# The last two expert units of a two-block transformer kernel, and the final norm behind them, regrouped by token tile

## The chip, the cores and the metric

One core of one Trainium2 chip runs the whole program. The metric is device time in microseconds of one execution, the median of several runs. The profile is of one further execution, with its own time. Below, PE is TensorE, DVE is VectorE, ACT is ScalarE, POOL is GpSimd and SP is SyncE.

## The reference, cut to what matters

The computation is two transformer layers followed by a third block whose feed-forward part (`peer_ffn`) mixes 16384 experts, and a last norm. 256 tokens, width 2048, all fp32. Only the end of it is touched:

```python
def chunk(args):
    hc, ec, gc = args
    a = jnp.einsum('cd,ced->ce', hc, w_u[ec]).astype(F32)
    coef = (gc * jax.nn.gelu(a)).astype(dt)
    return jnp.einsum('ce,ced->cd', coef, w_v[ec])
...
x = x + gate2 * peer_ffn(h2, peer_w_q[l], peer_sub_keys[l], peer_u[l], peer_v[l])
return rmsnorm(x, g_norm_final)
```

with `rmsnorm(x, g) = x * rsqrt(mean(x*x) + 1e-6) * g` along each token's 2048 values.

## The kernel before, in words

The kernel doesn't gather experts: it computes all 16384 for all 256 tokens. Weights come as a stream of 1 MB units (128 partitions x 2048 fp32), four to a group, into a ring of four slots (`ring`, `R = 4`), loaded by SP. The 16384 experts are cut into four parts (`PARTS`), each with 32 up units (`U0` to `U3`) and 32 down units (`V0` to `V3`). The last part, `V3`, is the end of the matmul work.

Each fp32 operand is split in two, a high part (`wh`, a copy rounded to fp32r, by ACT) and the rest (`wl`, ring minus `wh`, by DVE). A down unit multiplies 128 experts' coefficients (`stage_h` and `stage_l`, 128 x 256 tokens, split in the same manner) by 128 x 2048 weights in three passes (high x high, high x low, low x high). The results for 2 token tiles (t = 0, 1) of 128 tokens and 4 column blocks (d) of 512 lie in the 8 banks of PSUM (`ps`), bank 4t + d, and are summed there over the 32 units. So a unit is 2 x 3 x 4 = 24 matmuls of 128x128 by 128x512.

`wh`, `wl`, `stage_h` and `stage_l` have two halves, used in turn (c % 2). ACT may write a half only when PE has finished the unit before the last one (`act.wait_ge(unit_done, ...)` in `high`), and makes the weight's high part and then the stage's (`high_v`); DVE makes both low parts behind it (`low_v`) and signals `lo_done`, on which PE's `split` waits. The order of the work on each engine is written out by hand; nothing is reordered.

In the last group of V3, units c = 0, 1, 2 go by `down`, one after another (all of tile 0, then all of tile 1 in each). The last, c = 3, goes by `down_last` (L945 to L957) bank by bank in the order tile 0, d = 0 to 3, tile 1, d = 0 to 3, three matmuls each, and signals `y_ready` after each bank.

Behind that stands the tail, here called that:

1. DVE (L2697 to L2705): for tile 0, four times y = ps x gate2row into SBUF (`ysum[1]`), and POOL (L1675 to L1678) adds y to X. For tile 1, DVE does both, y and then X + y.
2. ACT (L1512 to L1516): the squares of each of the eight 512-wide blocks of X, each with its row sum into `ypart` (`fss_done`).
3. POOL (L1679, L1680, `group_squares` and `rsqrt`): when all eight sums are there, it adds the four sums of both tiles in two steps (L1544, L1546), forms mean + eps (L1532), and takes the power -0.5 of both (L1534), `frs_done`.
4. DVE multiplies the second half of tile 1 by `gfin` while this goes on (L2709), and then scales the three other halves of 1024 columns by the root and `gfin` (L2713, three instructions); ACT scales the second half of tile 1 by the root (L1519).
5. SP (L456 to L463) stores the four halves, 512 KB each, and waits for all four to land.

`hhl` (128 x 16 x 2 x 256) held the operand of the up units and is free by V3.

Of the kernel before, what the change touches and what calls it, by code (L numbers as in the profile page):

```python
# [23 lines left out]
P = 128  # L24
# [10 lines left out]
T = SEQ // P  # L35
# [154 lines left out]
def block(nc, stream, ada, cond, small, const1, const2, decays, keys, nbr_bias, g_post, g_final, x, out):  # L190
# [5 lines left out]
    def sem(name):  # L196
        return ctx.enter_context(nc.semaphore(name))

    with ctx:
# [138 lines left out]
        keyT = area(6144, 16, KEYS, buf=flat[1])  # L338
        gate2row = side
        gfin = area(0, DM, buf=flat[0])  # L340

        ysum = [area(4096, T, DM, buf=flat[i]) for i in range(2)]
        ysum2 = [area(HH + (KD + i * 8) * SEQ, T, DM // 2) for i in range(2)]
# [73 lines left out]
        y_used, y_bank, y_gate = sem("y_used"), sem("y_bank"), sem("y_gate")  # L417
        gfin_ready = sem("gfin_ready")
        frs_done, fss_done, out_done = sem("frs_done"), sem("fss_done"), sem("out_done")
        fin_ready, fin_scaled = sem("fin_ready"), sem("fin_scaled")  # L420
        y_ready, y_weighted = sem("y_ready"), sem("y_weighted")
        half_ready, half_copied = sem("half_ready"), sem("half_copied")
        x_first, x_second, x_gained = sem("x_first"), sem("x_second"), sem("x_gained")
# [13 lines left out]
        @blk.sync  # L437
        def _(sp):
            sp.dma_start(ring[:, 0, :], stream[0]).then_inc(w_ready[0], 16)
            sp.dma_start(SM[:, :], small).then_inc(small_ready, 16)  # L440
            sp.dma_start(X[:, 0, :], x[0, 0:P, :]).then_inc(x_load[0], 16)
            for half in range(2):
                cols = slice(half * (DM // 2), (half + 1) * (DM // 2))
                sp.dma_start(X[:, 1, cols], x[0, P:2 * P, cols]).then_inc(x_load[1 + half], 16)
            sp.dma_start(crow, cond.rearrange("p (a b) -> p a b", a=2)).then_inc(cond_ready, 16)
            for s in range(1, R):
                sp.dma_start(ring[:, s, :], stream[s]).then_inc(w_ready[s], 16)
            with sp.Fori(1, GROUPS) as g:
                for s in range(R):

                    sp.wait_ge(lo_done, g * R + (s + 1 - R))
                    sp.dma_start(ring[:, s, :], stream[g * R + s]).then_inc(w_ready[s], 16)

            sp.wait_ge(unit_done, G_OF["V3"] * R)
            sp.dma_start(gfin, g_final).then_inc(gfin_ready, 16)
            for j, (t, half) in enumerate(((0, 0), (1, 1), (0, 1), (1, 0))):  # L456
                cols = slice(half * (DM // 2), (half + 1) * (DM // 2))
                if j == 1:
                    sp.wait_ge(fin_scaled, 1)
                else:  # L460
                    sp.wait_ge(fin_ready, max(j, 1))
                sp.dma_start(out[0, t * P:(t + 1) * P, cols], X[:, t, cols]).then_inc(out_done, 16)
            sp.wait_ge(out_done, 16 * 4)  # L463

# [2 lines left out]
        def _(pe):  # L467
# [465 lines left out]
            def down_quarter(q):  # L933

                pe.wait_ge(g_used, (q + 1) * PART)
                pe.wait_ge(fm_free, N_U + min(q + 2, PARTS) * PART + R)
                g0 = G_OF[f"V{q}"]
                for c in range(R):
                    down(g0, c, c == 0, False, q == PARTS - 1 and c == 0)
                with pe.Fori(g0 + 1, g0 + PART_G - 1) as g:  # L940
                    for c in range(R):
                        down(g, c, False, False)
                for c in range(R - 1):
                    down(g0 + PART_G - 1, c, False, False)
                ends = q == PARTS - 1  # L945
                down_last(g0 + PART_G - 1, [(t, d) for t in range(T) for d in range(4)] if ends else BANK_ORDER, ends)

            def down_last(g, order, ends):

                split(g, R - 1)  # L950
                b = (R - 1) % 2
                for n, (t, d) in enumerate(order):
                    tok = slice(t * P, (t + 1) * P)
                    for j, (lhs, rhs) in enumerate(((stage_h, wh), (stage_h, wl), (stage_l, wh))):
                        last = mm(ps[:, 4 * t + d, :], lhs[:, b, tok], rhs[:, b, d * 512:(d + 1) * 512],
                                  start=False, stop=j == 2, skip_group_check=True)
# [90 lines left out]
        def _(act):  # L1047
# [438 lines left out]
            def down_quarter(q):  # L1486
                g0 = G_OF[f"V{q}"]
                with act.Fori(g0, g0 + PART_G - 1) as g:
                    down_slots(g, q)
                g = g0 + PART_G - 1  # L1490
                for c in range(R - 1):
                    high_v(g, c + 1, q)
                if q < PARTS - 2:
                    high(g + 1, 0).then_inc(hi_done, 1)

# [16 lines left out]
            for t in range(T):  # L1512
                for p in range(4):
                    cols = slice(p * 512, (p + 1) * 512)
                    act.wait_ge(x_second if t else x_first, p + 1)
                    f(squares[:, t, cols], X[:, t, cols], ACT.Square, accum_out=ypart[:, t, p:p + 1]).then_inc(fss_done, 1)  # L1516
            act.wait_ge(x_gained, 1)
            act.wait_ge(frs_done, 1)
            f(X[:, 1, DM // 2:], X[:, 1, DM // 2:], ACT.Copy, scale=rstd2[:, 1:2]).then_inc(fin_scaled, 1)  # L1519


        @blk.gpsimd
        def _(pool):
# [151 lines left out]
            for p in range(4):  # L1675
                cols = slice(p * 512, (p + 1) * 512)
                pool.wait_ge(y_weighted, p + 1)
                pl.tensor_tensor(X[:, 0, cols], X[:, 0, cols], ysum[1][:, 0, cols], ALU.add).then_inc(x_first, 1)  # L1678
            pool.wait_ge(fss_done, 4 * T)  # L1679
            group_squares(frs_done)  # L1680


        @blk.vector
        def _(dve):
# [977 lines left out]
            def down_quarter(q):  # L2662
# [7 lines left out]
                with dve.Fori(g0 + pieces, g0 + PART_G - 1) as g:  # L2670
                    for c in range(R):
                        low_v(g + (c + 1) // R, (c + 1) % R, q)
                for c in range(R - 1):
                    low_v(g0 + PART_G - 1, c + 1, q)
                if q < PARTS - 2:
                    first_batch(q + 1)
                    low(g0 + PART_G, 0).then_inc(lo_done, 1)
# [20 lines left out]
            for t in range(T):  # L2698
                for p in range(4):
                    w = block_of(p)  # L2700
                    dve.wait_ge(y_ready, 14 + 4 * t + p + 1)
                    tt(y[:, t, w], ps[:, 4 * t + p, :], gate2row[:, w], ALU.mult).then_inc(y_weighted, 1)  # L2702
                    if t:
                        dve.wait_ge(y_weighted, 4 + p + 1)
                        tt(X[:, 1, w], X[:, 1, w], y[:, 1, w], ALU.add).then_inc(x_second, 1)  # L2705
            dve.wait_ge(gfin_ready, 16)
            dve.wait_ge(fss_done, 4 * T)
            halves_of = [slice(0, DM // 2), slice(DM // 2, DM)]
            tt(X[:, 1, halves_of[1]], X[:, 1, halves_of[1]], gfin[:, halves_of[1]], ALU.mult).then_inc(x_gained, 1)  # L2709
            dve.wait_ge(frs_done, 1)  # L2710
            for t, half in ((0, 0), (0, 1), (1, 0)):
                w = halves_of[half]
                stt(X[:, t, w], X[:, t, w], rstd2[:, t:t + 1], gfin[:, w], ALU.mult, ALU.mult).then_inc(fin_ready, 1)  # L2713


# [177 lines left out]
```

## Time and profile before

| what | value |
|---|---|
| median of 3 runs | 2991.68 us (2991.61 to 2996.24) |
| the profiled execution | 2991.31 us |
| its span, first to last instruction | 2989.6 us |
| mean granted TensorE clock | 0.99 |
| PE busy | 2922.0 us, 98% of the span |
| DVE busy | 2142.3 us, 72% |
| ACT busy | 1304.0 us, 44% |
| POOL busy | 313.7 us, 10% |
| DMA, mean | 208 GB/s |
| end of the last matmul | 2973.2 us |

Each row of a timeline below has the start in us from the beginning of the span, the length in us, the engine, the line of the kernel, the operation, what it writes and reads, and how many instructions are merged in the row. The trace names a tile by its buffer: `act` is y (`ysum[1]`), `gfin` or the squares, `aring` is `gate2row`, `stat` holds POOL's sums and roots. A bracket tells how long the engine had been idle and what released it. `PE` is the matmuls, whose ends are modelled and overlap: the distance from one start to the next is what one costs. DVE's instructions overlap by some 0.08 us too. SPq is the queue of SP's DMA issues. The granted clock is 1.0 at 2.4 GHz and 0.5 at 1.2 GHz.

### The profile page before, as it was taken

What the parts mean: (1) busy time and instruction counts of PE and PEld (TensorE: products, weight loads), DVE (VectorE), ACT (ScalarE), POOL (GpSimd) and SP (SyncE); (2) the same over time, 40 slices, a digit from 0 to 9 for tenths busy, and PEclk for the clock granted to TensorE, in tenths of its full rate; (3) what the DMA queues carried; (4) which work ended last, traced back from release to release, by engine and by line L of the source; (5) the groups of instructions that cost most, each with busy time, mean ns of one, the idle gap of its engine ahead of it and who ended that gap; (6) DMA issues with size and microseconds to landing.
All of it is one profiled execution on the core that took longest, in us unless ns stands there. A gap on an engine that the chain in (4) does not pass through costs nothing.

```text
span 2989.6 us, 43346 instructions
## 1 busy us (share of the span) xinstructions
PE 2922.0 (98%) x15984; PEld 2476.0 (83%) x15984; DVE 2142.3 (72%) x2847; ACT 1304.0 (44%) x1655; POOL 313.7 (10%) x345
## 2 busy tenths in 40 slices
PE   7999999999999999999999999999999999999997
PEld 6888788888788888888888888888888888877886
DVE  6687776686776767677479688547884478888745
ACT  5343444443544333454345444444444444444443
POOL 1011020011021001010077300000000000000001
PEclk9999999999999999899999999999999999999999
DMA  8857477766567877246544455555545554455553
GB/s 320 291 215 273 160 261 258 266 246 235 189 237 268 289 280 256 96 167 225 185 157 179 171 182 181 184 190 190 182 172 191 189 193 173 180 177 176 191 189 138
DMA packets 99608, 620.53 MB, mean 208 GB/s; under 512 B 11056, under 2 KB 11184, under 8 KB 37040
## 3 DMA queue, kind: packets, MB, share of 16 engines
q1 hardware_dynamic: 70560, 509.88, 47.8%
q0 software_dynamic: 28944, 109.26, 10.1%
q8 instruction: 67, 1.10, 0.2%
q14 instruction: 37, 0.30, 0.0%
HBM read 616.99 MB, written 2.10 MB: 207 GB/s over the span
## 4 chain that ended last, share of the span: by engine, by line
PE 91%; DVE 5%; ACT 2%; POOL 1%; issue 1%; DMA 0%; DVEq 0%; SPq 0%; POOLq 0%; ACTq 0%
PE ps L539 28%; PE ps L501 18%; PE ps L929 17%; PE ps L541 14%; PE ps L981 5%; PE ps L893 1%; DVE wl L1764 1%; PE ps L700 1%; ACT wh L1049 1%; ACT BIG L1049 1%; POOL wl L1673 1%; PE ps L768 1%; DVE BIG L2225 1%; PE ps L624 0%; PE ps L744 0%
## 5 line engine op out<-in xcount | busy, mean ns | idle before, releaser
L1049 ACT ACTIVATE wh<-ring 128x2048 fp32r<-128x2048 f32 (+1 forms) x499 | 896.2, 1802 | 1338.0 <-PE ps L541 702.2
L1764 DVE TENSOR_TENSOR wl<-ring,wh 128x2048 fp32r<-128x2048 f32 (+1 forms) x434 | 988.3, 2277 | 623.0 <-ACT wh L1049 356.0
L539 PE MATMUL ps<-hhl,wh 128*128 128x512 f32 x3712 | 1316.8, 399 | 12.4 <-DVE wl L2408 3.3
L541 PE MATMUL ps<-hhl,wl 128*128 128x256 f32 x3712 | 1039.9, 280 | 0.0
L539 PEld LDWEIGHTS ps<-hhl,wh 128*128 128x128 f32 x3712 | 698.6, 188 | 176.9 <-issue 11.4
L541 PEld LDWEIGHTS ps<-hhl,wl 128*128 128x128 f32 x3712 | 702.6, 189 | 0.0
L501 PE MATMUL ps<-wh,hhl 128*128 128x512 f32 (+1 forms) x1728 | 528.7, 386 | 2.5 <-issue 1.2
L501 PEld LDWEIGHTS ps<-wh,hhl 128*128 128x128 f32 x1728 | 322.5, 188 | 71.0 <-DVE wl L1764 7.3
L501 PE MATMUL ps<-wl,hhl 128*128 128x512 f32 (+1 forms) x864 | 332.2, 384 | 0.0
L1780 DVE SCALAR_TENSOR_TENSOR aring<-aring,BIG 128x1024 f32<-128x1024 f32 x192 | 232.8, 1219 | 22.6 <-DMA aring<-in_ada 20.9
L929 PE MATMUL ps<-wh,stage_h 128*128 128x512 f32 x744 | 199.1, 389 | 1.9 <-issue 1.9
L929 PE MATMUL ps<-wl,stage_h 128*128 128x512 f32 x744 | 198.9, 389 | 0.0
L929 PE MATMUL ps<-wh,stage_l 128*128 128x512 f32 x744 | 198.8, 389 | 0.0
L1557 POOL DMA_DIRECT2D aring<-in_ada x192 | 102.5, 534 | 881.2 <-DVE aring L1780 863.5
L501 PEld LDWEIGHTS ps<-wl,hhl 128*128 128x128 f32 x864 | 162.8, 188 | 30.3
L1049 ACT ACTIVATE BIG<-ps 128x1024 f32<-128x1024 f32 (+4 forms) x171 | 99.7, 590 | 165.3 <-PE ps L501 87.1
L929 PEld LDWEIGHTS ps<-wh,stage_h 128*128 128x128 f32 x744 | 139.4, 188 | 31.6 <-issue 2.5
L929 PEld LDWEIGHTS ps<-wl,stage_h 128*128 128x128 f32 x744 | 139.7, 188 | 29.0
L929 PEld LDWEIGHTS ps<-wh,stage_l 128*128 128x128 f32 x744 | 139.7, 188 | 28.9
L1673 POOL TENSOR_TENSOR wl<-ring,wh 128x1024 fp32r<-128x1024 f32 x54 | 136.1, 2543 | 155.2 <-ACT wh L1049 153.9
L1678 POOL TENSOR_TENSOR X<-X,act 128x512 f32<-128x512 f32 x4 | 5.5, 1408 | 1280.1 <-DVE act L2702 1280.1
L981 PE MATMUL ps<-wh,pairs 128*128 128x512 f32 x480 | 136.1, 395 | 0.6 <-DVE pairs L2578 0.6
(284 smaller groups left out, 2492.3 us busy)
## 6 DMA issues: line engine op xcount, KB each, us to landing
ring<-in_stream SPq DMA_DIRECT2D x480, 1024.0 KB, 4.8
aring<-in_ada POOLq DMA_DIRECT2D x192, 512.0 KB, 4.9
BIG<-in_nbr_bias POOLq DMA_DIRECT2D x2, 1024.0 KB, 6.1
BIG<-in_g_post POOLq DMA_DIRECT2D x2, 1024.0 KB, 5.2
out<-X SPq DMA_DIRECT2D x4, 512.0 KB, 3.8
BIG<-in_decays POOLq DMA_DIRECT2D x2, 768.0 KB, 5.6
X<-in_x SPq DMA_DIRECT2D x1, 1024.0 KB, 7.4
X<-in_x SPq DMA_DIRECT2D x2, 512.0 KB, 8.8
```

What stands on the lines that cost most here:

```text
L501: last = mm(ps[:, 2 * pair + t, 0:cols], lhs[:, k, tok], rhs[:, s % 2, w], start=s == 0 and kk == 0 and j == 0, stop=s == R - 1 and kk == ...
L539: mm(ps[:, 4 + c, :], wh[:, c % 2, w], hhl[:, k, :, :].rearrange("p a b -> p (a b)"), start=(k == 0), stop=False, skip_group_check=True)
L541: last = mm(ps[:, 4 + c, 0:SEQ], wl[:, c % 2, w], hh[:, k, :], start=False, stop=(k == KD - 1), skip_group_check=True)
L700: last = mm(ps[:, 6 + buf, hh2 * SEQ:(hh2 + 1) * SEQ], v, probT[buf][:, hh2, kt, :], start=(kt == 0), stop=(kt == 1))
L768: last = mm(ps[:, r, P:3 * P], PF2[:, NQ + c, P:SEQ], k, start=True, stop=True)
L929: last = mm(ps[:, 4 * t + d, :], lhs[:, c % 2, tok], rhs[:, c % 2, d * 512:(d + 1) * 512], start=first and j == 0, stop=last_unit and j == ...
L981: last = mm(ps[:, 4 * t + 2 * p + d, :], pairs[c % 2][:, part, i2, tok], rhs[:, c % 2, at:at + 512], start=first and i2 == 0 and j == 0, s ...
L1049: return nc.scalar.activation(o, i, func, **kw)
L1557: pool.dma_start(aring[:, h, :], ada[first + i, h]).then_inc(a_ready[h], 16)
L1673: pl.tensor_tensor(wl[:, c % 2, cols], ring[:, c, cols], wh[:, c % 2, cols].bitcast(F32), ALU.subtract).then_inc(lo_done if half else lo_h ...
L1764: return tt(blocks(wl[:, c % 2, :], cols), blocks(ring[:, c, :], cols), blocks(wh[:, c % 2, :].bitcast(F32), cols), ALU.subtract)
L1780: stt(w, w, 1.0, crow[:, h, :], ALU.mult, ALU.mult, accum_out=mod_parts[:, bass.ds(first * 2 + j, 1)]).then_inc(a_used, 1)
```

## The change

It touches the last group of V3 and the tail; nothing ahead of these.

- **Extra buffers for the last unit.** `last_h` and `last_l`, each 128 x 2048, are views of the idle `hhl`. The weights of unit c = 3 are split into these and not into `wh` and `wl`, so ACT and DVE needn't wait for PE to be done with unit 1.
- **Tile by tile.** PE's `down_ends` does tile 0 of unit 2 (12 matmuls), tile 0 of unit 3 (12 matmuls, a `y_ready` after each bank), and then for each d tile 1 of unit 2 and of unit 3 (6 matmuls and a `y_ready`). These are the same 48 matmuls in another order.
- **Sums weighted in PSUM.** For tile 1, DVE writes ps x gate2row back into the bank and adds it to X from there.
- **Roots per tile in early sums.** POOL does each tile by itself: with three of the four squares' sums there it adds those and forms the partial mean + eps (three instructions); when the fourth comes it does one fused multiply-add and one power.
- **VectorE alone scales.** ACT's scaling of the second half of tile 1 and DVE's product ahead of it go. DVE scales the four halves in the order of tile and half, waiting once per tile for its root, and SP stores in that order.

```diff
+        last_h, last_l = [hhl[:, at:at + 4, :, :].rearrange("p a b c -> p (a b c)") for at in (0, 4)]
@@ sync
-            for j, (t, half) in enumerate(((0, 0), (1, 1), (0, 1), (1, 0))):
+            for j in range(4):
+                t, half = j // 2, j % 2
                 cols = slice(half * (DM // 2), (half + 1) * (DM // 2))
-                if j == 1:
-                    sp.wait_ge(fin_scaled, 1)
-                else:
-                    sp.wait_ge(fin_ready, max(j, 1))
+                sp.wait_ge(fin_ready, j + 1)
                 sp.dma_start(out[0, t * P:(t + 1) * P, cols], X[:, t, cols]).then_inc(out_done, 16)
@@ tensor, down_quarter
+                ends = q == PARTS - 1
+                for c in range(R - 2 if ends else R - 1):
                     down(g0 + PART_G - 1, c, False, False)
...
+            def down_ends(g):
+
+                def bank(c, t, d):
+                    tok, cols, b = slice(t * P, (t + 1) * P), slice(d * 512, (d + 1) * 512), c % 2
+                    high, low = (last_h[:, cols], last_l[:, cols]) if c == R - 1 else (wh[:, b, cols], wl[:, b, cols])
+                    for j, (lhs, rhs) in enumerate(((stage_h, high), (stage_h, low), (stage_l, high))):
+                        last = mm(ps[:, 4 * t + d, :], lhs[:, b, tok], rhs, start=False, stop=c == R - 1 and j == 2,
+                                  skip_group_check=True)
+                    return last
+
+                split(g, R - 2)
+                for d in range(4):
+                    bank(R - 2, 0, d)
+                split(g, R - 1)
+                for d in range(4):
+                    bank(R - 1, 0, d).then_inc(y_ready, 1)
+                for d in range(4):
+                    bank(R - 2, 1, d)
+                    bank(R - 1, 1, d).then_inc(y_ready, 1)
@@ scalar, down_quarter
-                for c in range(R - 1):
+                for c in range(R - 1 if q < PARTS - 1 else R - 2):
                     high_v(g, c + 1, q)
+                if q == PARTS - 1:
+                    act.wait_ge(w_ready[R - 1], 16 * (g + 1))
+                    f(last_h, ring[:, R - 1, :], ACT.Copy).then_inc(last_high, 1)
+                    act.wait_ge(unit_done, g * R + (R - 2))
+                    f(stage_h[:, (R - 1) % 2, :], act_e[q % 2][:, PART - 1, :], ACT.Copy).then_inc(hi_done, 1)
@@ scalar, tail
-            act.wait_ge(x_gained, 1)
-            act.wait_ge(frs_done, 1)
-            f(X[:, 1, DM // 2:], X[:, 1, DM // 2:], ACT.Copy, scale=rstd2[:, 1:2]).then_inc(fin_scaled, 1)
@@ gpsimd, tail
-            pool.wait_ge(fss_done, 4 * T)
-            group_squares(frs_done)
+            for t in range(T):
+                col = slice(t, t + 1)
+                pool.wait_ge(fss_done, 4 * t + 3)
+                steps(pl.tensor_tensor(ss2[:, col], ypart[:, t, 0:1], ypart[:, t, 1:2], ALU.add))
+                steps.done()
+                steps(pl.tensor_tensor(ss2[:, col], ss2[:, col], ypart[:, t, 2:3], ALU.add))
+                steps.done()
+                steps(pl.tensor_scalar(ss2[:, col], ss2[:, col], 1.0 / DM, EPS, ALU.mult, ALU.add))
+                steps.done()
+                pool.wait_ge(fss_done, 4 * t + 4)
+                pool.sem_inc(pool_passed, 1)
+                steps(pl.tensor_scalar(ms2[:, col], ypart[:, t, 3:4], 1.0 / DM, ss2[:, col], ALU.mult, ALU.add))
+                steps.done()
+                pl.tensor_tensor(rstd2[:, col], ms2[:, col], power[:, 0:1], ALU.pow).then_inc(frs_done, 1)
@@ vector, down_quarter
-                for c in range(R - 1):
+                for c in range(R - 1 if q < PARTS - 1 else R - 2):
                     low_v(g0 + PART_G - 1, c + 1, q)
+                if q == PARTS - 1:
+                    dve.wait_ge(last_high, 1)
+                    tt(last_l, ring[:, R - 1, :], last_h.bitcast(F32), ALU.subtract)
+                    dve.wait_ge(hi_done, (g0 + PART_G) * R)
+                    b = (R - 1) % 2
+                    tt(stage_l[:, b, :], act_e[q % 2][:, PART - 1, :], stage_h[:, b, :].bitcast(F32), ALU.subtract).then_inc(lo_done, 1)
@@ vector, tail
-                    tt(y[:, t, w], ps[:, 4 * t + p, :], gate2row[:, w], ALU.mult).then_inc(y_weighted, 1)
+                    weighted = ps[:, 4 + p, :] if t else y[:, 0, w]
+                    tt(weighted, ps[:, 4 * t + p, :], gate2row[:, w], ALU.mult).then_inc(y_weighted, 1)
                     if t:
                         dve.wait_ge(y_weighted, 4 + p + 1)
-                        tt(X[:, 1, w], X[:, 1, w], y[:, 1, w], ALU.add).then_inc(x_second, 1)
+                        tt(X[:, 1, w], X[:, 1, w], weighted, ALU.add).then_inc(x_second, 1)
             dve.wait_ge(gfin_ready, 16)
-            dve.wait_ge(fss_done, 4 * T)
-            halves_of = [slice(0, DM // 2), slice(DM // 2, DM)]
-            tt(X[:, 1, halves_of[1]], X[:, 1, halves_of[1]], gfin[:, halves_of[1]], ALU.mult).then_inc(x_gained, 1)
-            dve.wait_ge(frs_done, 1)
-            for t, half in ((0, 0), (0, 1), (1, 0)):
-                w = halves_of[half]
+            for t, half in ((0, 0), (0, 1), (1, 0), (1, 1)):
+                w = slice(half * (DM // 2), (half + 1) * (DM // 2))
+                if half == 0:
+                    dve.wait_ge(frs_done, t + 1)
                 stt(X[:, t, w], X[:, t, w], rstd2[:, t:t + 1], gfin[:, w], ALU.mult, ALU.mult).then_inc(fin_ready, 1)
```

## Rows read from the trace of the kernel before

**Rows 1.** The page, part 1: busy time, share of the span, instructions.
```profile
PE 2922.0 (98%) x15984; PEld 2476.0 (83%) x15984; DVE 2142.3 (72%) x2847; ACT 1304.0 (44%) x1655; POOL 313.7 (10%) x345
```

**Rows 2.** The chain of waits from 2900 us on (start, length, what).
```profile
2967.77 0.69 PE ps L955 x3
...
2977.33 0.70 DVE X L2705
...
2978.05 0.73 ACT act L1049 x2
...
2979.13 1.06 POOL stat L1546
...
2981.41 1.28 DVE X L2713
...
2983.88 1.20 DVE X L2713
```

**Rows 3.** The timeline of the last two units: operands, then matmuls.
```profile
2956.99 1.92 ACT L1049 ACTIVATE wh<-ring 128x2048 fp32r<-128x2048 f32 x1 [3.22 <-PE ps L929]
2958.81 0.40 ACT L1049 ACTIVATE stage_h<-act 128x256 fp32r<-128x256 f32 x1
2959.24 2.29 DVE L1764 TENSOR_TENSOR wl<-ring,wh 128x2048 fp32r<-128x2048 f32 x1 [2.81 <-ACT stage_h L1049]
2961.45 0.42 DVE L2356 TENSOR_TENSOR stage_l<-act,stage_h 128x256 fp32r<-128x256 f32 x1
2962.17 1.07 PE L929 MATMUL ps<-wh,stage_h 128*128 128x512 f32 x4
...
2967.61 0.39 PE L955 MATMUL ps<-wh,stage_h 128*128 128x512 f32 x1
...
2972.82 0.39 PE L955 MATMUL ps<-wh,stage_l 128*128 128x512 f32 x1
```

**Rows 4.** The timeline of the tail on DVE, ACT and POOL (each in a narrow window).
```profile
2969.17 0.69 DVE L2702 TENSOR_TENSOR act<-ps,aring 128x512 f32<-128x512 f32 x1
2971.84 1.31 POOL L1678 TENSOR_TENSOR X<-X,act 128x512 f32<-128x512 f32 x1
2971.93 1.76 DVE L2705 TENSOR_TENSOR X<-X,act 128x512 f32<-128x512 f32 x1
2975.29 0.68 DVE L2702 TENSOR_TENSOR act<-ps,aring 128x512 f32<-128x512 f32 x1
2975.48 0.61 ACT L1049 ACTIVATE act<-X 128x512 f32<-128x512 f32 x1
2976.00 0.69 DVE L2705 TENSOR_TENSOR X<-X,act 128x512 f32<-128x512 f32 x1
```

**Rows 5.** The timeline around POOL's small instructions, in the tail and near 433 us.
```profile
432.86 0.69 DVE L2052 SCALAR_TENSOR_TENSOR BIG<-X,BIG 128x512 f32<-128x512 f32 x1
433.07 0.52 POOL L1571 TENSOR_SCALAR stat<-stat 128x2 f32<-128x2 f32 x1
...
2978.85 0.20 POOL L1544 TENSOR_TENSOR stat<-stat 128x4 f32<-128x4 f32 x1 [4.03 <-ACT act L1049]
2978.87 1.25 DVE L2709 TENSOR_TENSOR X<-X,act 128x1024 f32<-128x1024 f32 x1 [0.86 <-ACT act L1049]
2980.38 0.19 POOL L1532 TENSOR_SCALAR stat<-stat 128x2 f32<-128x2 f32 x1 [0.20 <-POOL stat L1546]
2980.65 0.72 POOL L1534 TENSOR_TENSOR stat<-stat,SM 128x2 f32<-128x2 f32 x1
```

**Rows 6.** DMA of 2982 to 2990 us in 40 slices of 0.2 us; landing of L462.
```profile
GB/s 0 0 0 0 0 0 0 143 389 410 369 430 389 451 348 451 369 410 389 410 410 389 430 369 471 348 451 328 471 389 430 410 389 246 0 0 0 0 0 0
...
DMA to landing us min/median/max: 2.7/3.8/4.1
```

**Rows 7.** Waits of PE in total; a stretch with PE's clock after one.
```profile
PE ps L539 <- DVE act L1773: 2.6, 1, 2.6
...
1585.00:1590.00 5.00, 3.42 (x11) 0.66 0.18 23
```

More of the change, by code:

```diff
@@ L419, in block @@
         frs_done, fss_done, out_done = sem("frs_done"), sem("fss_done"), sem("out_done")
-        fin_ready, fin_scaled = sem("fin_ready"), sem("fin_scaled")
+        fin_ready, last_high = sem("fin_ready"), sem("last_high")
         y_ready, y_weighted = sem("y_ready"), sem("y_weighted")
@@ L942, in down_quarter, with down_last @@
                         down(g, c, False, False)
-                for c in range(R - 1):
+                ends = q == PARTS - 1
+                for c in range(R - 2 if ends else R - 1):
                     down(g0 + PART_G - 1, c, False, False)
-                ends = q == PARTS - 1
-                down_last(g0 + PART_G - 1, [(t, d) for t in range(T) for d in range(4)] if ends else BANK_ORDER, ends)
-            def down_last(g, order, ends):
+                if ends:
+                    down_ends(g0 + PART_G - 1)
+                else:
+                    down_last(g0 + PART_G - 1)
+            def down_last(g):
                 split(g, R - 1)
                 b = (R - 1) % 2
-                for n, (t, d) in enumerate(order):
+                for n, (t, d) in enumerate(BANK_ORDER):
                     tok = slice(t * P, (t + 1) * P)
@@ L956, in down_last @@
                                   start=False, stop=j == 2, skip_group_check=True)
-                    last.then_inc(y_ready if ends or n < 7 else unit_done, 1)
+                    last.then_inc(y_ready if n < 7 else unit_done, 1)
+            def down_ends(g):
[15 more added lines that the diff above has]
+                    bank(R - 1, 1, d).then_inc(y_ready, 1)
             def down_half_last(g, c, p):
@@ L2672, in down_quarter @@
                         low_v(g + (c + 1) // R, (c + 1) % R, q)
-                for c in range(R - 1):
+                for c in range(R - 1 if q < PARTS - 1 else R - 2):
                     low_v(g0 + PART_G - 1, c + 1, q)
+                if q == PARTS - 1:
[4 more added lines that the diff above has]
+                    tt(stage_l[:, b, :], act_e[q % 2][:, PART - 1, :], stage_h[:, b, :].bitcast(F32), ALU.subtract).then_inc(lo_done, 1)
                 if q < PARTS - 2:
```

## The prediction

> **What bounds the kernel now.** I read the page first: PE is busy 98% of the span [rows 1], so the body is bound by matmuls, and the change takes none of them away. It can only pay where PE is not the bound. The chain of waits shows where: PE until bank 0's end at 2968.45, and from there another chain, DVE, ACT, POOL, DVE, and the store [rows 2]. The last matmul starts at 2972.82 and takes 0.39, so PE ends at E = 2973.21 [rows 3], and the span at 2989.6. The tail behind E is 16.4 us. The whole question is how much of it goes, and whether E stays.
>
> I cut the tail into four pieces. (a) E to the last X sum of DVE, 2978.03 (it starts at 2977.33 and takes 0.70 [rows 2]): 4.82. (b) To the last square, 0.75 with the handover, to 2978.78 [rows 2]. (c) POOL's statistics to DVE's first scaling at 2981.41 [rows 2]: 2.63. (d) Three scalings to 2985.08: 3.67, so 1.20 from start to start (1.28 + 2 x 1.20) [rows 2], and then 4.52 to the end of the span, in which the stores run. The sum is 4.82 + 0.75 + 2.63 + 3.67 + 4.52 = 16.39.
>
> **PE and the operands: E stays.** The last 24 matmuls start between 2967.61 and 2972.82, 5.21/23 = 0.2265 each [rows 3]. The new order has the same 48 from 2962.17 on. `down_ends` asks for unit 3's operands after 12, at 2962.17 + 12 x 0.2265 = 2964.89, where the old order asked at 2967.61. ACT casts unit 2 in 2956.99 to 2959.21 [rows 3]. It then casts `last_h` at once, 1.92 [rows 3], to some 2961.1. The cast of stage half 1 must wait for unit 1's end, about 2962.4, and takes 0.40 [rows 3], to 2962.85. DVE makes unit 2's low parts in 2959.24 to 2961.87 [rows 3], `last_l` by 2961.8 + 2.29 = 2964.1, and the last stage part at 2964.0 to 2964.45 (2.21 and 0.42 as in [rows 3]). That is 0.44 ahead of PE's question. The old order had 0.30 there (the same 2.63 one unit of 24 x 0.2265 = 5.44 later, so from 2964.68 to 2967.31, against 2967.61). On ACT nothing is queued behind its new wait but the squares, and on DVE the wait for `last_high` is met 0.7 before. The ring's slot isn't late: ACT's bracket names PE, not a load [rows 3]. So E = 2973.21. The cost is zero while that 0.44 covers; beyond it each us late is a us of E.
>
> **Piece (a), 4.82 becomes 1.44.** Tile 0's banks are ready from 2964.89 + 2 x 0.2265 + 0.39 = 2965.73 on, 0.68 apart, and DVE follows at once: a product starts 0.04 after its bank (2969.17 [rows 4] against 2969.13 for bank 1). Tile 0 is off DVE by 2968.5. Tile 1's banks are ready at 2969.13, 2970.49, 2971.85 and 2973.21, 6 matmuls or 1.36 apart. DVE's pair costs 0.71 (2975.29 to 2976.00) plus 0.61 (to the next product): 1.32 [rows 4]. It keeps up by 0.04. So the last pair starts at 2973.25, its sum at 2973.96, and ends at E + 1.44 = 2974.65.
>
> Before, part of these 4.82 us was a struggle with POOL: DVE's first X sum took 1.76 [rows 4] and not 0.69, while one of POOL's four adds (1.31 from 2971.84) held it off. Products that read PSUM took 0.69 beside POOL's adds [rows 4]. The new sum reads y from PSUM, so I price it at 0.69. No row has DVE writing PSUM. Bounds: no dearer than reading it (0.69, my value, the nearest row), and at most what the disturbed sum took, 1.76. A gain is excluded, since a row with either source takes 0.68 to 0.69.
>
> **Piece (b)**: 0.75 stays, to 2975.4. ACT isn't late: its squares follow POOL's four adds (the first at 2965.77 + 0.69 + 0.1 = 2966.6; each 1.31 [rows 4] less an overlap of 0.06, so to 2971.6), 0.61 each [rows 4]; the seventh starts at about 2973.5 and ends at 2974.25.
>
> **Pieces (c) and (d): POOL's chain now runs beside DVE's scaling.** DVE's tile 0 scalings start at 2974.57, as the root of tile 0 is there: POOL does its five instructions behind its last add, 2971.65 to about 2973.5. They run to 2977.04 (1.20 + 1.27). POOL's chain for tile 1, undisturbed, would be: three small ones at 0.28 each from 2974.3, then after the eighth square at 2975.4 the fused one (0.27) and the power (0.72) [rows 5], root at 2976.5. Then it is hidden and DVE would never wait.
>
> But it isn't undisturbed. The row of 2978.87 shows DVE on an SBUF-with-SBUF product, and POOL's L1546, issued at 2979.13, lasts 1.06 [rows 2] and ends 0.06 after DVE's 2980.12 [rows 5]; by itself such an instruction takes 0.20 [rows 5]. The same at 433.07 for a scalar_tensor_tensor, the form of the scaling: POOL's 0.52 ends with DVE's [rows 5]. So a small POOL instruction that starts within a scaling ends when this one ends. By this rule POOL's first small one gets through (2974.3), the second, due at 2974.6, is held to 2975.85, the third, behind it, to 2977.1, and the fused one and the power run while DVE is idle: 2977.2, 2977.5, root at 2978.2. DVE waits 1.2 us, scales from 2978.25, and ends at 2980.7. If the second gets in front of the first scaling (0.03 us decide) the root comes at 2977.9 and DVE ends at 2980.4. I take 2980.7.
>
> **The store.** Before, data flow without a gap at about 400 GB/s from 2983.5 to 2988.8 [rows 6]: 2 MB in 5.2 us, so the stores were bound by bandwidth, and DVE's last scaling at 2985.08 waited behind older data. The landings say the same: 2.7 for the first (0.8 to start, 1.3 of data, 0.6 to land), 4.1 for the last [rows 6]. In the new kernel halves come at 2975.8, 2977.0, 2979.5 and 2980.7. The first two are out before the third; the fourth finds 0.1 of the third ahead. It is issued at 2980.75, lands 2.8 later at 2983.55, and the end stands 0.4 behind the landing, as before (2985.12 + 4.1 = 2989.2 against 2989.6). End: 2983.9.
>
> The page "DMA: Bandwidth & Descriptors" of the Trainium skill, section "Anatomy of one DMA", fits a transfer as 2.0 us plus the bytes at 436 GB/s, which would be an estimate of 3.2 us for 512 KB. The lone landing of 2.7 [rows 6] is shorter, and the measurement decides; by the page's figure the sum would come out 0.5 later, at a gain of 5.2.
>
> **The sum.** 2989.6 - 2983.9 = 5.7: (a) 3.4 less; (b) nothing; (c) and (d) up to the last scaling, before 2.63 + 3.67 = 6.30, now 2980.7 - 2975.4 = 5.3, 1.0 less; the store 4.52 to 3.2, 1.3 less. Against the profiled execution, 2991.31 - 5.7 = 2985.6; the median is 0.37 above it, so 2991.68 - 5.7 = 2986.0. A measurement of this kernel can tell some 0.2%, 6.0 us, from no change, a limit at 2985.7: my number is just on the "same" side of it.
>
> **The rivals.**
> Rival 1: POOL is not held by scalings. Then the root is there at 2976.5, DVE ends at 2974.57 + 3 x 1.20 + 1.27 = 2979.4, and the stores, 1.2 apart against 1.3 of data each, end at 2982.7. Gain 6.9: 2984.8. Against it: both held rows of [rows 5]. For it: held or not is decided by hundredths.
> Rival 2: the pair in PSUM is dearer. With one instruction of the pair at 1.04 and not 0.69 (the mean of the four old sums, 0.7 to 1.76) the pair is 1.67 against PE's 1.36, so DVE falls behind by 0.31 in each of three banks and ends 1.3 later; a part of this lies beside POOL's chain. Gain 4.4 to 5: 2987.
> Rival 3, slower: PE stops at the question for unit 3, because its low parts come L late, and its clock halves. The row: PE waited 2.6 us once, and the granted clock was 0.66 over the 5 us around the end of that wait, which is 3.4 us at the 1.2 GHz level (5 x 0.34 / 0.5) [rows 7]. If the low level held for all of the 36 matmuls left, that is 36 x 0.2265 = 8.2 us. It decides from L + 8.2 = 5.7 (not faster) and makes it slower by over 0.2% from L = 3.5; at L = 4 the time is 2986.0 + 12.2 = 2998.2. Against it stands the cover of 0.44, and that the instructions are those of the 30 units before.
> Rival 4: the change doesn't shorten the store, as the last landing keeps 4.1 (or takes the page's fixed part). Gain 4.4 to 5.2: 2986.5 to 2987.3. Against it: the gapless flow of before.
>
> **How the numbers follow.** My case 0.60, rival 1 0.18, rival 2 0.08, rival 4 0.11, rival 3 0.03. In my own case the gain runs from 5.3 to 6.2 (the second POOL instruction gets through, 6.0; an error of 0.3 in pieces of this length), and passes 6.0 some 3 times in 10. So faster by over 0.2%: 0.60 x 0.3 + 0.18 = 0.36, and a few hundredths for a median that falls by chance: 0.39. Slower 0.03. Same 0.58. The range: from rival 1's 2984.8 less 0.4 to rival 2 and 4's 2987.2.
>
> **What would show it.** Matmuls without a gap from 2962 to 2973.2 (E stays). The last X sum 1.4 behind the last matmul, at 0.69. POOL's instructions of 0.2 stretched to about 1.2 and ending with DVE's scalings, and DVE idle for 1.2 ahead of the third scaling; without that gap it is rival 1. A landing of 2.8 for the last store. I would be wrong above all by a gap in PE at the third unit, or by sums in PSUM over 0.7.

## The result, and the profile after

| | before | after |
|---|---|---|
| median | 2992.89 us (2985.78 to 2998.14, 22 runs) | 2988.01 us (2981.90 to 2993.51, 22 runs) |
| ratio of after to before | | 0.9984, 95% interval 0.9977 to 0.9991 |
| the profiled execution | 2991.31 us | 2985.30 us |
| its span | 2989.6 us | 2983.6 us |
| end of the last matmul, E | 2973.21 us | 2970.35 us |
| from E to the end of the span | 16.4 us | 13.25 us |
| granted clock | 0.990 | 0.994 |

The change makes the kernel faster, by 4.9 us on 2992.9 in the medians (2.7 to 6.9 by the interval of the ratio), which is less than the 0.2%, 6.0 us, that the prediction counted as the same. I had given 2986.0, with 2984.4 to 2987.2; the median of 2988.0 lies above that.

The profiled span fell by 6.0 us, which looks like my 5.7, and isn't: 2.86 of it are E, the body's end, which the change doesn't touch, and which differs from execution to execution (2970.4 to 2979.5 over the ten profiles of this study). The seven profiles with the new order on PE have E from 2970.35 to 2978.88, the three with the old one from 2973.21 to 2979.47: that shows no shift of E, and could not show one of a microsecond or two. What belongs to the change is what lies behind E, and there the gain is 16.4 - 13.25 = 3.1 us. So all that follows is counted from E.

The page, part 1, of the kernel after (for [rows 1]): PE is the bound, as before.

```profile
PE 2916.4 (98%) x15984; PEld 2469.0 (83%) x15984; DVE 2144.3 (72%) x2847; ACT 1302.0 (44%) x1654; POOL 312.0 (10%) x351
```

The timeline of the kernel after, last two units and operands (for [rows 3]), one engine behind the other:

```profile
2962.02 0.61 PE L967 MATMUL ps<-hhl,stage_h 128*128 128x512 f32 x2
...
2969.96 0.39 PE L967 MATMUL ps<-hhl,stage_l 128*128 128x512 f32 x1
...
2956.25 1.91 ACT L1071 ACTIVATE hhl<-ring 128x2048 fp32r<-128x2048 f32 x1
...
2961.12 0.42 DVE L2716 TENSOR_TENSOR stage_l<-act,stage_h 128x256 fp32r<-128x256 f32 x1
```

The last low part ends at 2961.54 and unit 3's first matmul starts at 2962.02, with no gap in PE. The cover was 0.48 (I had 0.44). The order costs PE nothing.

The same kernel's timeline of the tail on DVE and POOL (for [rows 4, 5]):

```profile
2970.38 0.70 DVE L2745 TENSOR_TENSOR ps<-ps,aring 128x512 f32<-128x512 f32 x1
2971.11 0.69 DVE L2748 TENSOR_TENSOR X<-X,ps 128x512 f32<-128x512 f32 x1
2971.72 2.47 DVE L2754 SCALAR_TENSOR_TENSOR X<-X,stat,act 128x1024 f32<-128x1024 f32 x2
2975.42 2.48 DVE L2754 SCALAR_TENSOR_TENSOR X<-X,stat,act 128x1024 f32<-128x1024 f32 x2 [1.22 <-POOL stat L1716]
...
2971.49 0.19 POOL L1706 TENSOR_TENSOR stat<-stat 128x1 f32<-128x1 f32 x1 [0.79 <-ACT act L1071]
...
2971.76 1.28 POOL L1708 TENSOR_TENSOR stat<-stat 128x1 f32<-128x1 f32 x1
2973.13 1.11 POOL L1710 TENSOR_SCALAR stat<-stat 128x1 f32<-128x1 f32 x1
...
2974.82 0.56 POOL L1716 TENSOR_TENSOR stat<-stat,SM 128x1 f32<-128x1 f32 x1
```

Up to here the tail goes as forecast. The last sum ends 1.45 behind E. The first small POOL instruction gets through, the second and the third are held to the ends of the two scalings, DVE idles for 1.22 us, scales again at E + 5.07 and ends at E + 7.55 (2977.90). I had E + 7.5.

Then it goes otherwise. I had the end 3.2 behind that, at E + 10.7, and it came 5.7 behind. The waits of SP's queue and the instructions of line 199 (the close of the program, where each engine drains its queue and the engines meet) show where. First the kernel after:

```profile
SPq L199 <- PEq L199: 2.8, 1, 2.8
SPq L199 <- DMA out<-X: 2.4, 1, 2.4
...
L199 PEldq DRAIN  x1: 4267/4267/4267, 2966.1 to 2966.1; - x1
...
L199 POOLq DRAIN  x1: 8617/8617/8617, 2974.8 to 2974.8; - x1
...
L199 SPq COMPARE_BRANCH  x1: 38/38/38, 2980.7 to 2980.7; - x1
L199 SPq DRAIN  x1: 7/7/7, 2980.8 to 2980.8; - x1
```

Then the kernel before, the same two views:

```profile
SPq L199 <- DMA out<-X: 3.6, 1, 3.6
SPq L199 <- PEq L199: 0.2, 1, 0.2
...
L199 POOLq DRAIN  x1: 8781/8781/8781, 2980.6 to 2980.6; - x1
...
L199 SPq COMPARE_BRANCH  x1: 38/38/38, 2989.3 to 2989.3; - x1
L199 SPq DRAIN  x1: 7/7/7, 2989.4 to 2989.4; - x1
```

The numbers of a DRAIN are its length in ns and its start. SP's COMPARE_BRANCH is the first thing that SP does behind its wait for the stores, so its start tells when the last one has landed. In the kernel before, SP waited 3.6 for the last landing, which came at 2989.3, and 0.2 more at the close. In the kernel after, the stores are landed by 2980.7 (each takes 2.6 to 2.7; I had 2.8), and SP waits another 2.8. The view names PE's queue for this, but PE's DRAIN was over at 2966.1 + 4.27 = 2970.4. The one that ends last is POOL's: 8.617 us long in after, from 2974.8 to 2983.4; 8.781 in before, to 2989.4, where SP's own DRAIN stands too. Its start is that of POOL's power, which it waits for (0.56 here, 0.72 before), so what is left is 8.0 us behind the end of POOL's last instruction, in both kernels.

Theory drain: there are two paths to the end of the span, and the longer one sets it: 8.0 us behind POOL's last instruction plus 0.2, or the last landing plus 0.4 (in the kernel before, 2989.2 to 2989.6). Rival close: it stands some 3 us behind the last landing, whoever closes.

### The profile page after: what moved, and what is told of

Read it like the earlier page. It is cut to its first block, busy times and chain, and to the rows that moved or that the text cites. A ratio compares the mean times of both kernels' runs of the same rounds, so it can differ in the third digit from the quotient of the medians.

```text
span 2983.6 us, 43350 instructions
## 1 busy us (share of the span) xinstructions
PE 2916.4 (98%) x15984; PEld 2469.0 (83%) x15984; DVE 2144.3 (72%) x2847; ACT 1302.0 (44%) x1654; POOL 312.0 (10%) x351
## 4 chain that ended last, share of the span: by engine, by line
PE 90%; DVE 5%; ACT 2%; POOL 1%; issue 1%; DMA 0%; DVEq 0%; SPq 0%; POOLq 0%; ACTq 0%
PE ps L538 28%; PE ps L500 18%; PE ps L928 17%; PE ps L540 14%; PE ps L1003 5%; PE ps L892 1%; ACT BIG L1071 1%; DVE wl L1800 1%; PE ps L699 1%; ACT wh L1071 1%; PE ps L767 1%; PE ps L623 0%; DVE BIG L2261 0%; PE ps L990 0%; PE ps L957 0%
## 5 line engine op out<-in xcount | busy, mean ns | idle before, releaser
L538 PEld LDWEIGHTS ps<-hhl,wh 128*128 128x128 f32 x3712 | 698.2, 188 | 178.1 <-issue 12.9
```

The lines of the kernel that those rows point to most:

```text
L538: mm(ps[:, 4 + c, :], wh[:, c % 2, w], hhl[:, k, :, :].rearrange("p a b -> p (a b)"), start=(k == 0), stop=False, skip_group_check=True)
```

## The experiments

All are counted from E, the end of the last matmul of that run's profile. Each figure behind E is from one profiled execution.

**e1, POOL does no roots.** In kernel after, POOL's loop over the tiles is taken out.

```diff
 ACT:
+            f(spare[:, 0:1], one, ACT.Sqrt)      # ahead of the squares: loads the table
...
-  ACT.Square, accum_out=...
+  ACT.Square, scale=DM ** -0.5, accum_out=...
...
+            for t in range(T):
+                act.wait_ge(mean_done, t + 1)
+                f(ms2[:, t:t + 1], ss2[:, t:t + 1], ACT.Sqrt).then_inc(root_done, 1)
 DVE, ahead of each tile's scalings:
-                    dve.wait_ge(frs_done, t + 1)
+                    dve.wait_ge(fss_done, 4 * t + 4)
+                    v.tensor_reduce(ss2[:, col], ypart[:, t, 0:4], AX, ALU.add).then_inc(frs_done, 1)
...
+                    ts(ss2[:, col], ss2[:, col], EPS, None, ALU.add).then_inc(mean_done, 1)
+                    dve.wait_ge(root_done, t + 1)
+                    v.reciprocal(rstd2[:, col], ms2[:, col]).then_inc(frs_done, 2)
```

> Kernel after, with the eight sums' statistics taken off POOL: DVE adds and ACT takes the root, DVE the reciprocal. POOL's last instruction is its fourth add to X, which ends 1.5 us before the last matmul (E). Theory drain: the program's end waits for POOL's queue, whose DRAIN ends 8.05 us behind the end of POOL's last instruction (kernel before: 2981.37 to 2989.42; after: 2975.38 to 2983.43). Then POOL is done at E + 6.5 and the end is set by the stores: DVE's last scaling at about E + 7.7, its landing 2.7 later, end at E + 10.8. Rival close: the end stands some 3 us behind the last landing whatever POOL does (after: landing 2980.6, end 2983.6), as the barrier or PE's queue takes that long: then the end is at about E + 13.4.

Its timeline of POOL, its waits of SP's queue and its line 199:

```profile
2969.10 5.08 POOL L1706 TENSOR_TENSOR X<-X,act 128x512 f32<-128x512 f32 x4 [1277.57 <-DVE act L2734]
...
SPq L199 <- PEq L199: 0.2, 1, 0.2
...
L199 POOLq DRAIN  x1: 11159/11159/11159, 2971.0 to 2971.0; - x1
...
L199 SPq COMPARE_BRANCH  x1: 38/38/38, 2986.8 to 2986.8; - x1
```

E is 2975.70 and the span 2987.2: the end is at E + 11.5. DVE's last scaling ends at E + 8.36, 0.8 later than in after, and still the program ends 1.75 earlier. POOL's DRAIN ends at 2971.0 + 11.16 = 2982.2, again 8.0 behind its last add (2974.18). The landing is at 2986.8 and the end 0.4 behind it, so once POOL is early the close costs no more than in the kernel before. Rival close is out. (The forecast by theory drain was E + 10.8: the sums and roots on DVE and ACT took longer than I had given them, and the scalings ended at E + 8.36 and not E + 7.7.)

**e2, POOL does one more small thing, late.** Kernel after, with

```diff
+            pool.wait_ge(fin_ready, 4)
+            pl.memset(spare[:, 0:64], 0.0)
```

> Kernel after, and POOL writes a 128x64 memset once DVE's four scalings are done; nothing needs it. Theory drain: the end moves to 8.05 behind that memset's end: E + 7.55 + 0.2 + 8.05 = E + 15.8, and 0.15 for the barrier, E + 16.0. Rival close: nothing else is late, so the end stays at E + 13.25. If only the power's length or POOL's reads count in the DRAIN, the end also stays near E + 13.25.

Its timeline of POOL, line 199, and waits of SP's queue:

```profile
2978.20 0.15 POOL L1718 MEMSET spare<- 128x64 f32 x1 [2.58 <-DVE X L2756]
...
L199 POOLq DRAIN  x1: 8169/8169/8169, 2978.2 to 2978.2; - x1
...
SPq L199 <- PEq L199: 5.5, 1, 5.5
```

E is 2970.99, the span 2986.6: E + 15.6. A memset of 0.15 us that nobody needs makes the program 2.4 us longer than after, and SP waits 5.5 us behind the landing. So neither the power nor POOL's reads matter: the 8.0 follows a power, an add and a memset alike. (The forecast was 0.4 later. POOL's second small instruction got through in this run, 0.03 behind the start of the scaling, where in after it stood 0.04 behind and was held; the root came at E + 4.63, the second outcome of my prediction: DVE ended at E + 7.15 and not E + 7.55.)

**e3, gfin read from PSUM.** Kernel after, with one SBUF input less in each scaling:

```diff
 ACT, ahead of the squares:
+            for p in range(4):
+                act.wait_ge(y_weighted, p + 1)
+                f(ps[:, p, :], gfin[:, p * 512:(p + 1) * 512], ACT.Copy).then_inc(gfin_psum, 1)
 DVE:
+            gfin_rows = ps[:, 0:4, :].rearrange("p a b -> p (a b)")
...
-                stt(X[:, t, w], X[:, t, w], rstd2[:, t:t + 1], gfin[:, w], ...)
+                stt(X[:, t, w], X[:, t, w], rstd2[:, t:t + 1], gfin_rows[:, w], ...)
```

> Kernel after, with gfin copied by ACT into the four banks of tile 0 as these come free, and the scalings reading it there: each has one SBUF input. Theory lock (POOL's small instructions are held by DVE instructions with two SBUF inputs alone): POOL's 1.28 and 1.11 fall to 0.19 each, the root of tile 1 is there at about E + 3.3, DVE scales without a gap and ends at E + 6.3. Rival: any scaling of DVE holds POOL, or the row's lengths are POOL's own: they stay above 1, DVE idles 1.2, end as in after. On the end of the span: theory drain gives pow's end at E + 3.3 plus 8.05 plus 0.15, E + 11.5; rival close gives the last landing E + 9.1 plus 3, E + 12.1.

Its timeline of DVE and POOL:

```profile
2980.25 4.85 DVE L2759 SCALAR_TENSOR_TENSOR X<-X,stat,ps 128x1024 f32<-128x1024 f32 x4
...
2980.30 0.19 POOL L1712 TENSOR_TENSOR stat<-stat 128x1 f32<-128x1 f32 x1
2980.57 0.19 POOL L1714 TENSOR_SCALAR stat<-stat 128x1 f32<-128x1 f32 x1
...
2981.64 0.56 POOL L1720 TENSOR_TENSOR stat<-stat,SM 128x1 f32<-128x1 f32 x1
```

The 1.28 and 1.11 of after are 0.19 and 0.19, in the midst of the same scalings. DVE scales without a gap and ends at E + 6.22. That shows the hold for what it is: in these runs DVE's scalings with two SBUF inputs hold POOL's small instructions; with one of the two in PSUM they don't. E is 2978.88 and the span 2990.4, so the end is at E + 11.5: POOL's power ends at E + 3.32, and 8.0 + 0.2 behind that is E + 11.5. DVE was done 1.3 earlier than in after, POOL's power 1.7 (E + 3.3 against E + 5.03), and the end moved by 1.7.

The page "SBUF — State Buffer" of the Trainium skill, section "Who interferes with whom", has this as a rule: a VectorE instruction with two SBUF inputs contends with a GpSimd instruction that reads SBUF. The runs agree, 1.28 us against 0.19.

**e4, the old order on PE.** Kernel after, with `down`, `down_last`, `high_v` and `low_v` for units 2 and 3 as before:

```diff
+                for c in range(R - 1):
+                    down(g0 + PART_G - 1, c, False, False)
                 ends = q == PARTS - 1
-                for c in range(R - 2 if ends else R - 1):
-                    down(g0 + PART_G - 1, c, False, False)
...
-                    down_ends(g0 + PART_G - 1)
+                down_last(g0 + PART_G - 1, [(t, d) for t in range(T) for d in range(4)] if ends else BANK_ORDER, ends)
```

> Kernel after with PE's last two units and their operands as in the kernel before (unit by unit, no extra buffers); PSUM sums, early sums and DVE's scalings stay. Banks come 0.68 apart and DVE's pair takes 1.32. Expected from PE's end E: tile 1's four pairs start at E - 2.0 and run to E + 3.4 (against 1.45 in after), as tile 0's products end just ahead. POOL's four adds start at about E - 3.9 and end at E + 1.1 without being held. The root of tile 1 and all behind it come about 2 later than in after: DVE ends at E + 9.4, POOL's power at about E + 7, and the end by theory drain at E + 15.2; by rival close, E + 12.1 (landing) + 3 = E + 15.1. It prices the order at 2.0 of the gain.

Its timeline of DVE and POOL:

```profile
2976.81 0.69 DVE L2714 TENSOR_TENSOR X<-X,ps 128x512 f32<-128x512 f32 x1
...
2977.91 0.84 POOL L1678 TENSOR_TENSOR stat<-stat 128x1 f32<-128x1 f32 x1 [0.78 <-ACT act L1048]
2978.82 1.11 POOL L1680 TENSOR_TENSOR stat<-stat 128x1 f32<-128x1 f32 x1
...
2980.80 0.56 POOL L1688 TENSOR_TENSOR stat<-stat,SM 128x1 f32<-128x1 f32 x1
```

E is 2974.08, so the last sum ends at E + 3.42, as expected, the power at E + 7.28, and the span (2989.6) at E + 15.5. The order by tiles is worth 15.5 - 13.25 = 2.3 us. All other edits together are worth 16.4 - 15.5 = 0.9. Both theories gave nearly the same end here, so it tells nothing between them.

**e5, both roots in one chain.** Kernel after, with POOL's statistics as in the kernel before:

```diff
-            for t in range(T):
-                col = slice(t, t + 1)
...
+            pool.wait_ge(fss_done, 4 * T)
+            group_squares(frs_done)
...
-                    dve.wait_ge(frs_done, t + 1)
+                    dve.wait_ge(frs_done, 1)
```

> Kernel after with POOL's statistics as in the kernel before (both tiles in one chain, once all eight squares are there), and DVE's four scalings behind that one root. No scaling runs beside POOL, so nothing holds it: the chain of five (0.20, 0.20, 0.19, 0.72 and their gaps) runs from E + 2.2 to E + 3.9. DVE scales without a gap from E + 3.9 to E + 8.8. By theory drain POOL's queue is done at E + 11.9 and the last landing is at E + 11.6, end at E + 12.1, which is 1.1 EARLIER than in after although DVE ends 1.2 later. If instead the last scaling and its store set the end in after, as forecast, the end here is later than in after: 13.25 + 1.2 = E + 14.5.

Its timeline of DVE and POOL, the waits of SP's queue, and line 199:

```profile
2979.08 4.87 DVE L2742 SCALAR_TENSOR_TENSOR X<-X,stat,act 128x1024 f32<-128x1024 f32 x4 [2.61 <-POOL stat L1558]
...
2978.24 0.72 POOL L1558 TENSOR_TENSOR stat<-stat,SM 128x2 f32<-128x2 f32 x1
...
SPq L199 <- DMA out<-X: 2.6, 1, 2.6
SPq L199 <- PEq L199: 0.2, 1, 0.2
...
L199 SPq COMPARE_BRANCH  x1: 38/38/38, 2986.9 to 2986.9; - x1
```

E is 2975.01, the span 2987.3: E + 12.3, a whole microsecond EARLIER than after. DVE sits idle for 2.61 us and ends at E + 8.94, 1.4 later than in after. But nothing holds POOL, its power ends at E + 3.95 and not E + 5.03, so the path by POOL is over at E + 12.15. The last landing is at 2986.9, and 0.4 behind it is E + 12.3: the stores end last here, by 0.1 to 0.2. The early sums of the change put POOL's last instructions beside the scalings; they cost 1.0 us in after.

**e6, tile 1's weighted sums in SBUF.**

```diff
-                    weighted = ps[:, 4 + p, :] if t else y[:, 0, w]
+                    weighted = y[:, t, w]
```

> Kernel after with tile 1's weighted sums in SBUF as in the kernel before, so that each sum of X has two SBUF inputs. Theory lock: POOL's last two adds and DVE's first two sums hold each other off; sums of over 1 us, the last sum ends at about E + 2.5 and not E + 1.46, and POOL's power and the end come about 1 later, E + 14.2. Rival (the four adds of POOL are over before it matters, and PE's pace hides it): the last sum at E + 1.5, end at E + 13.3.

Its timeline of DVE and POOL:

```profile
2974.58 1.08 DVE L2748 TENSOR_TENSOR X<-X,act 128x512 f32<-128x512 f32 x1
...
2976.29 1.08 DVE L2748 TENSOR_TENSOR X<-X,act 128x512 f32<-128x512 f32 x1
...
2979.33 0.69 DVE L2748 TENSOR_TENSOR X<-X,act 128x512 f32<-128x512 f32 x1
...
2976.78 0.64 POOL L1706 TENSOR_TENSOR stat<-stat 128x1 f32<-128x1 f32 x1
```

Two sums take 1.08, POOL's first small instruction 0.64 and not 0.19, the last sum ends at E + 2.12 (E is 2977.90), and the span (2991.9) is 14.0 behind E. So PSUM for y is worth 0.75 us. I had 0.95: the two sums lost less to POOL's adds than I gave them.

**e7, the kernel before, with the roots off POOL.** For both tiles at once, else as before:

```diff
-            pool.wait_ge(fss_done, 4 * T)
-            group_squares(frs_done)
 DVE:
+            v.tensor_reduce(ss2, ypart, AX, ALU.add).then_inc(sum_done, 1)
...
+            ts(ss2, ss2, 1.0 / DM, EPS, ALU.mult, ALU.add).then_inc(mean_done, 1)
...
-            dve.wait_ge(frs_done, 1)
+            dve.wait_ge(root_done, 1)
+            v.reciprocal(rstd2, ms2).then_inc(frs_done, 1)
```

> Kernel before with the roots taken off POOL (DVE sums, ACT square root, DVE reciprocal, for both tiles at once); all else as before. It asks what the stores alone allowed in the kernel before, where POOL's DRAIN ended 0.2 behind the last landing. POOL's DRAIN ends at about E + 9.6 here. The root comes 0.8 earlier (E + 7.4), so do the scalings, and the stores at 400 GB/s end at E + 15.2: span end at E + 15.5 against 16.39. If POOL's DRAIN alone had set the end of the kernel before, the end would fall by several us.

Its line 199 and the waits of SP's queue:

```profile
L199 POOLq DRAIN  x1: 11569/11569/11569, 2977.5 to 2977.5; - x1
...
L199 SPq COMPARE_BRANCH  x1: 38/38/38, 2994.6 to 2994.6; - x1
...
SPq L199 <- DMA out<-X: 3.6, 1, 3.6
SPq L199 <- PEq L199: 0.2, 1, 0.2
```

POOL's DRAIN ends at 2989.1 of a span of 2995.0, so it bounds nothing. E is 2979.47 and the end at E + 15.5, 0.9 less than before, which is what the scalings' earlier start gives (E + 7.27 against E + 8.20). The landing is at 2994.6, 0.4 ahead of the end, and SP's 0.2 at the close is there although POOL was done long before. So in the kernel before the stores alone put the end at 2989.2 + 0.4, where it is, and POOL's DRAIN with its 0.2 puts it there too. To read before as bound by stores was not wrong; the tie hid the second path.

**b1, a version with a shorter tail than both.** Kernel after; POOL keeps tile 0's root alone, and tile 1's goes by DVE and ACT, the sums in between tile 0's two scalings:

```diff
 POOL:
-            for t in range(T):
+            for t in range(1):
 ACT, behind the squares:
+            act.wait_ge(mean_done, 1)
+            f(ms2[:, 1:2], ss2[:, 1:2], ACT.Sqrt).then_inc(root_done, 1)
 DVE, in the loop of scalings:
+                if (t, half) == (0, 1):
+                    dve.wait_ge(fss_done, 4 * T)
+                    v.tensor_reduce(ss2[:, 1:2], ypart[:, 1, 0:4], AX, ALU.add).then_inc(sum_done, 1)
+                    dve.wait_ge(sum_done, 1)
+                    ts(ss2[:, 1:2], ss2[:, 1:2], 1.0 / DM, EPS, ALU.mult, ALU.add).then_inc(mean_done, 1)
+                if (t, half) == (1, 0):
+                    dve.wait_ge(root_done, 1)
+                    v.reciprocal(rstd2[:, 1:2], ms2[:, 1:2]).then_inc(sum_done, 1)
```

> Kernel after with POOL left only tile 0's root, done at E + 0.36 in after (E: end of the last matmul). Tile 1's is taken by DVE (one sum of four and one multiply-add, put between tile 0's two scalings), ACT (square root, its table loaded ahead) and DVE (reciprocal). Theory drain: POOL's DRAIN ends at E + 0.4 + 8.0 = E + 8.4 and is no longer the bound; DVE's scalings start at E + 1.4, 2.9, 4.3, 5.5 and end at E + 6.8; the last store lands about 2.8 later and the span ends at E + 10.0, 3.3 us shorter behind E than after and 6.4 than before: a ratio to before of 0.9979. Rival close (end some 3 us behind the last landing): E + 12.6, ratio 0.9987.

Its timeline of DVE, line 199, and the waits of SP's queue:

```profile
2975.82 1.28 DVE L2766 SCALAR_TENSOR_TENSOR X<-X,stat,act 128x1024 f32<-128x1024 f32 x1
...
2977.27 1.28 DVE L2766 SCALAR_TENSOR_TENSOR X<-X,stat,act 128x1024 f32<-128x1024 f32 x1
...
2978.66 2.48 DVE L2766 SCALAR_TENSOR_TENSOR X<-X,stat,act 128x1024 f32<-128x1024 f32 x2
...
L199 POOLq DRAIN  x1: 8636/8636/8636, 2974.2 to 2974.2; - x1
...
L199 SPq COMPARE_BRANCH  x1: 38/38/38, 2983.9 to 2983.9; - x1
...
SPq L199 <- PEq L199: 0.2, 1, 0.2
```

E is 2974.44; DVE ends at E + 6.70, POOL's DRAIN at E + 8.4, the last landing is at 2983.9, and the span (2984.3) ends 0.4 behind it, at E + 9.9. The timed ratio to before is 0.9977, 95% interval 0.9968 to 0.9986 (medians 2986.11 us of 11 runs and 2995.08 of 15). The tails alone give 1 - 6.5/2995 = 0.9978. Its interval overlaps that of the change itself (0.9977 to 0.9991), so that it is faster than the kernel after is read from the profiles (9.9 against 13.25 behind E) and not shown by the times.

The ends side by side, in us behind E (the landing by the start of SP's COMPARE_BRANCH; for before, by the prediction's 2989.2):

| kernel | POOL's last instruction ends | + 8.2 | DVE's last scaling ends | last landing + 0.4 | span ends |
|---|---|---|---|---|---|
| before | 8.16 | 16.4 | 11.87 | 16.4 | 16.4 |
| after | 5.03 | 13.2 | 7.55 | 10.7 | 13.25 |
| e1 | -1.52 | 6.7 | 8.36 | 11.5 | 11.5 |
| e2 | 7.36 | 15.6 | 7.15 | 10.3 | 15.6 |
| e3 | 3.32 | 11.5 | 6.22 | 9.6 | 11.5 |
| e4 | 7.28 | 15.5 | 9.80 | 12.9 | 15.5 |
| e5 | 3.95 | 12.15 | 8.94 | 12.3 | 12.3 |
| e6 | 5.71 | 13.9 | 8.22 | 11.4 | 14.0 |
| e7 | 1.61 | 9.8 | 10.95 | 15.5 | 15.5 |
| b1 | 0.36 | 8.6 | 6.70 | 9.9 | 9.9 |

In every row the span ends with the larger of the third and the fifth column, within 0.1. POOL's path is the longer one in after, e2, e3, e4 and e6, the stores' in e1, e5, e7 and b1; in before they tie.

## Why the prediction was right or wrong

**The body and E: right.** No gap in PE, a cover of 0.48 where I had 0.44.

**Piece (a), 4.82 to 1.44: right,** 1.45 was measured. My value of 0.69 for a product written into PSUM was 0.70. Rival 2 is out. e4 and e6 split it: the order is worth 2.3 us at the end of the span, and PSUM for y 0.75.

**Pieces (c) and (d): right to 0.1,** with the two held instructions and the gap of 1.22. e3 shows the cause and rules rival 1 out for this kernel. The second outcome, by a few hundredths of a microsecond, came up in e2. What I didn't see is that holding POOL costs more than DVE's gap.

**The store: right as far as the stores go.** The landing took 2.7 and was at 2980.7, E + 10.3. Rival 4 is out. A lone store took 2.6 to 2.7 in after, e1 and b1. The Trainium skill's page "DMA: Bandwidth & Descriptors", section "Anatomy of one DMA", gives the fit behind the prediction's estimate of 3.2 for DMAs that GpSimd issues. These stores were issued by SP, so the 3.2 was an estimate carried over from another path, and their 2.6 to 2.7 doesn't speak against the fit.

**The step that failed: that the last landing sets the end, "the end stands 0.4 behind the landing, as before (2985.12 + 4.1 = 2989.2 against 2989.6)".** The 0.4 itself was right: where POOL is early (e1, e5, e7 and b1), the end stands 0.4 behind the landing. But the sum has the stores' path alone. It leaves out a second one, the close of POOL, which it put at nothing without a reason: POOL's DRAIN ends 8.0 behind POOL's last instruction, and the program 0.2 behind that. In the kernel before the two paths end together; in the new kernel the stores allow E + 10.3 + 0.4 = E + 10.7, as I had, and POOL ends at E + 5.03 + 8.0 + 0.2 = E + 13.25. So the gain was oversized by 2.55: 3.1 us and not 5.7. e1, e2 and e5 show it from three sides: take POOL's end away and the span shortens although DVE is later; add a late POOL instruction and it grows; undo the early sums and it shortens by 1.0. The chain of waits didn't show this in the kernel before: it follows busy instructions, and stopped at DVE's scaling. The length of POOL's DRAIN stood in the view of line 199 all the same.

**Rival 3's threshold.** "L + 8.2 = 5.7" has no L above zero: had the low clock level held for the 36 matmuls left, the 8.2 alone would have taken more than the gain. The bound of L = 3.5 for 0.2% slower comes out (3.5 + 8.2 - 5.7 = 6.0). PE had no gap, so it never came up.

**The base.** My number stood on a median of 2991.68 from three runs; over 22 it is 2992.89, which alone would move 2986.0 to 2987.2, the edge of the range. With the gain of 3.1 it would be 2989.8, which lies within what the ratio's interval gives (0.9977 to 0.9991 of 2992.89 is 2986.0 to 2990.2); the measured 2988.0 is 1.8 below it. So the median is my 2986.0, plus 1.2 for the base, plus 2.55 for POOL's close, less 1.8 that stays open. That the measured gain of 4.9 lies nearer to my 5.7 than the tail's 3.1 does is luck, and so is the outcome "same", to which I had given 0.58 by way of a tail that gains 5.7. What sets E from one execution to the next by up to 9 us wasn't tried. The range left no room for it: it was built from the bounds of the tail, and the scatter of the three runs that I had (4.6 us) was already wider than the range.

**Worth by part,** from E: order by tiles 2.3; PSUM for y 0.75; roots per tile -1.0; the sum of all edits 3.1. Each of the three is what undoing that part alone costs, and such figures need not add up. They come to 2.05, and 1.05 is left. Most of it is the product of DVE that went (L2709), beside which POOL's L1546 took 1.06 in the kernel before. e5 has the same chain on POOL without that product: there this instruction took 0.19, and POOL's power ended 2.5 behind DVE's last sum (2976.47 to 2978.96), against 3.35 in before (2978.02 to 2981.37). DVE scaling alone, with another order of the stores, wasn't tried by itself.

## What to carry to other kernels

Ask of the end of a kernel which engine is last to close, not only which transfer lands last: list the instructions of the line that closes the program, for every queue, add up each path, and take the longer. An engine whose drain is long should get its last instruction early, and a small instruction on it may cost more than a large one elsewhere. And when two things end within some tenths of a microsecond of each other, shortening one gains what the other allows: name both before pricing either.

## What the runs showed of the hardware that I had not expected

- POOL's DRAIN at the close ended 8.0 us behind the end of its last instruction in all ten profiles, after a power, an add and a memset alike. PE's, ACT's and DVE's ended with their last instruction (in the kernel after, PE's at 2970.4 with E at 2970.35). Why POOL's takes so long stays open.
- A POOL that ends 1.1 us earlier, at the cost of a DVE idle for 2.6 us (e5), made the end 1.0 us earlier.
- POOL's two small instructions took 1.28 and 1.11 beside scalings with both inputs in SBUF (after), and 0.19 each with one input in PSUM (e3). One that started 0.03 behind the start of a scaling got through (e2), one 0.04 behind was held (after).
- Writing PSUM from DVE cost no more than writing SBUF: 0.70 us for a product of 128x512 in after, against 0.69 [rows 4].
